# Attention values projected straight into token-major tiles, in a one-layer hybrid decoder on eight cores

### Which function is being tuned?

```python
ATT_GROUPS = ((128, 1), (512, 4), (2048, 16))   # (window, dilation) per head group
...
    hg_q, hg_f, hg_i, hg_og, att, gate_hg, gate_att = jnp.split(u @ w_in, points, axis=-1)
...
    qkv = att.reshape(B, S, N_ATT_GROUPS, 3, ATT_HEADS, ATT_HEAD_DIM)
    for g, (window, dilation) in enumerate(ATT_GROUPS):
        o, lse = _dilated_group(qkv[:, :, g, 0], qkv[:, :, g, 1], qkv[:, :, g, 2], window, dilation,
                                slopes[g * ATT_HEADS:(g + 1) * ATT_HEADS])
...
def _dilated_group(q, k, v, window, dilation, slopes):
...
    def to_blocks(a):                                    # position p = l*d + r -> (B, nb, BLK, d, H, E)
...
    o = jnp.einsum('bnrhqk,bnkrhe->bnqrhe', p, vband).reshape(B, Sp, H, E)[:, :S]
```

### What does the change do?

The v projection leaves the loop over token tiles. For each of the 16 value tiles of a block, 128 tokens of `xnT` (columns `t0`, `t0+d`, ...) are now the stationary operand and the 128 columns of the v weights are the moving one; 8 such products are accumulated into a quarter of a bank, and the bank, with four tiles, is evicted once into `va`. The transposes, the tile `vT` and its evictions are gone; banks are counted 12 to a block in place of 16 (with two banks from block 3 on, as before). The order tables of TensorE, ScalarE, VectorE and GpSimd are other ones.

```diff
     def proj_bank(n):
-        return (3, 2)[n % 2] if n >= KB * 16 else 3
+        return (3, 2)[n % 2] if n >= KB * 12 else 3
...
         def att_proj():
+            pe.wait_ge(s["xn1"], 32)
             for k in range(12):
-                for s_ in range(3):
+                d, units = geom(2 - k % 3)[:2]
+                for s_ in range(2):
                     for tt in range(4):
...
                         for kc in range(8):
-                            i = h.matmul(banks[B][:], lhsT=watt[s_][:, kc * 128:(kc + 1) * 128], rhs=xnT[:, kc, tsl(tt)], start=kc == 0, stop=kc == 7)
+                            i = h.matmul(banks[proj_bank(n)][:], lhsT=watt[s_][:, kc * 128:(kc + 1) * 128], rhs=xnT[:, kc, tsl(tt)],
+                                         start=kc == 0, stop=kc == 7)
...
+                pe.wait_ge(s["watt2"], 16 * (k + 1))
                 for u4 in range(4):
-                    n = 16 * k + 12 + u4
-                    bbf = banks[proj_bank(n)].bitcast(BF16)
-                    pe.wait_ge(s["aev"], 16 * k + 12)
+                    n = 12 * k + 8 + u4
                     proj_free(n)
                     for q4 in range(4):
-                        u = u4 * 4 + q4
-                        i = h.transpose(bbf[:, q4 * 128:(q4 + 1) * 128], vT[:, u * 128:(u + 1) * 128], ident)
-                    i.then_inc(s["apj"], 1)
-                    yield
+                        r, nk = units[4 * u4 + q4]
+                        t0 = nk * 128 * d + r
+                        for kc in range(8):
+                            i = h.matmul(banks[proj_bank(n)][:, q4 * 128:(q4 + 1) * 128], lhsT=xnT[:, kc, t0:t0 + 127 * d + 1:d],
+                                         rhs=watt[2][:, kc * 128:(kc + 1) * 128], start=kc == 0, stop=kc == 7)
+                        if q4 == 3:
+                            i.then_inc(s["apj"], 1)
+                        if q4 % 2 == 1:
+                            yield
...
-                for s_ in range(3):
-                    dst, sc = ((qR[b], 0.125), (kR[b], 1.0), (vT, 1.0))[s_]
+                for s_ in range(2):
+                    dst, sc = ((qR[b], 0.125), (kR[b], 1.0))[s_]
...
-                    h.activation(out=va[b][:, u4 * 4:(u4 + 1) * 4, :, 0:64],
-                                 in_=banks[proj_bank(n)].bitcast(BF16)[:, 0:512].rearrange("p (u a e) -> p u a e", u=4, a=2),
+                    h.activation(out=va[b][:, u4 * 4:(u4 + 1) * 4, :, 0:64], in_=banks[proj_bank(n)][:, :].rearrange("p (u a e) -> p u a e", u=4, a=2),
                                  func=AF.Copy).then_inc(s["aev"], 1)
```

More of the change, by code:

```diff
@@ L30 @@
 ORDER_PE = """
[L31 to L40, removed]
@@ L41 @@
-u2 q4 A q2 A q A q A u A2 u A u3 A u A3 u3 A u A2 u3 A u A2 u2 A43 B96 w4 c w2 c w2 c w2 c w2 c w2 c w2 c w2 c w4 c w
-c w g2 c2 w5 c w c w2 c w2 c w4 c w c w g3 c2 w4 c w2 c w2 c w2 c w4 c w c w g3 c2 w4 c w2 c w2 c g c g235 d g2 d g2
-d g2 d g3 d g3 d g d2 g5 d g d2 g4 d g3 d2 g4 d g d g2 d3 g2 d4 g d
+a8 f9 a8 f10 a4 f4 a4 f3 a3 f2 a f6 a4 f240 b f2 b f2 b2 f3 b f3 b f b f b f3 b f2 b f3 b2 f4 b f2 p2 b3 p2 v2 q2 v2
+p s2 v2 p v2 p s v2 q2 p s4 q s q p2 q v2 s2 q s q2 p2 q s4 p s v2 p q s2 p s v2 p q2 s5 v2 p2 v2 s2 p v2 s p q v p2
@@ new lines @@
+v s4 p2 s v2 q s2 p2 s v2 p2 q2 s4 v s p2 v p s2 p q s q v2 q2 s5 p2 q p s2 p v s v q v2 u s4 v s p2 v p s p s v s v
+u q v2 q s4 u p s p v2 u2 s2 q2 p s v2 u p q2 s4 q s p2 u2 q s2 p v s v p q2 s4 q s u p2 q s2 q s v p2 q v q s4 v s
+p2 u v p s2 p u s v2 q v u v s4 q s v p2 v s2 p2 s q3 s4 q s v p2 v s2 q s q p2 q s4 u s q u q v s2 q s q v q2 s4 q u
+s u v2 q s2 q s q3 s4 q s u q u q2 u2 q2 u2 q2 A u2 A q2 u2 A2 q2 u A2 u A u q2 u q2 u2 q u q u q2 u3 q u q3 u3 q u
+q3 u2 q9 u q2 u q u2 q u q7 A q2 u q2 u q u q u q3 u2 q2 u q4 u q2 u q2 u q u3 q4 u2 q2 u2 q3 u q u3 q5 u q u q u q2
@@ new lines @@
+u q2 u2 q u2 q3 u q u3 q3 u3 q u q3 u2 q9 u q4 u2 q u q u q4 A q8 u3 q2 u2 q2 u q u2 q3 u q2 u3 q u q5 u2 q u q u q4
+u3 q2 u q3 u q2 u2 q4 u q3 u3 q2 u q6 u3 q u q7 u3 q2 u q6 u q u2 q5 A2 u3 q2 u2 q2 u2 q u q u q2 u q u q3 u q3 u q3
+u2 q u q2 u q A u A u2 A u A2 q2 u q3 u3 q5 u q2 u A u A2 u A2 u2 A u2 A3 u3 A u A3 u A7 u3 A3 u A3 u A54 B90 w4 B3
+c2 w B3 w4 c w4 c2 w2 c2 w3 c w6 c2 w2 c w2 g c g w4 c2 w2 c2 w8 c w c w7 c2 w3 c2 w4 c2 w g2 c w2 c2 w4 c g2 c g2 c
+g c g3 c g234 d g2 d g2 d g d g5 d g d g d g d g8 d4 g3 d g2 d g4 d2 g3 d g d7
@@ L44 @@
 """
 ORDER_ACT = """
[L46 to L54, removed]
+a8 f a4 f a2 f2 a2 f a6 f2 a2 f21 02 f60 b38 p b2 p5 v3 p4 q p2 v2 q v s3 q p4 v q p2 q v2 s3 v3 p4 q v3 s p s p s q
@@ new lines @@
+v p3 v p3 v p3 s p s2 p2 v3 q p4 v3 p2 s q s2 p3 v p v2 p2 q v3 s3 q p4 v p q p v s3 u p v p u p4 v2 u s v s2 u q v3
+p q p3 v2 p2 v q s u s2 u p4 q p v3 q s3 u q p5 q p2 v s u s2 p2 v p4 v q s3 p3 v3 q p q s p2 s2 v3 q p4 q s3 u2 q p2
+q v3 q u s u s2 u v q v2 q2 s u s2 q u2 q u2 q u2 q u2 A q u2 A q u2 q u q u3 q u2 q u2 q u2 q u2 q u2 q t q t2 q t2
+q t q t2 u q u3 q t q t q t4 q t2 q3 u2 q u q u q4 u2 q u2 q u2 q u q u2 q u q u2 q u2 q u q u q A q u4 q u q u q u2
+q u4 q u2 q u2 q t q2 t2 q t2 q t2 q t3 q u2 q u2 q t4 q t2 q3 u2 q3 u2 q2 u2 q u2 q u2 q u q2 u3 q2 u2 q u2 q u q u
@@ L55 @@
+q2 u2 q2 u2 q u2 t q t3 q2 u2 q u2 t q u2 q t3 q2 u2 t q t q2 u t u q t3 q t2 u q2 u3 A q2 u4 q4 u q u q u q u3 q2 u2
+A u2 q u3 q u q u2 q3 A u2 A u4 A u4 A u2 A u2 A t5 A u2 t A20 t4 B2 t6 B28 c2 B2 c12 g c20 g c g c g c g c g2 c2 g81
+d50
 """
 ORDER_DVE = """
-0 a 0 a x5 a x3 a x8 f a f2 a2 f x3 a x5 f2 x8 f146 p2 f11 y8 f5 p f p2 y8 p f p2 f4 p f4 y8 f6 y8 s2 o v o s9 v p2
-s4 p s2 v s7 p2 v s4 p s2 v s7 p2 s4 p s9 v p2 s4 p s2 v s7 p2 v s4 p s2 v s7 p2 s2 v s2 p s9 p2 s4 p s2 v s7 p2 v s4
@@ L59 @@
[L59 to L62, removed]
+02 a2 x8 a2 f x8 a f a f2 a f x8 a f2 x8 f145 p2 f11 y6 f4 y2 f3 y2 f2 y6 f6 y8 f6 y8 p3 s2 v p s9 o p2 s v s3 p s9
+p2 v s4 v s8 p v s p2 s4 p s2 p s2 p s5 v o p s2 p s2 v p s5 p s4 v p2 s4 p v s9 p2 s2 v s2 p s9 p2 u s2 u s2 p s2 v
@@ L63 @@
+s7 u p2 u v u s4 v u s4 p s5 u p u2 p s2 v s2 p s9 u p2 u s4 v s6 p s3 u p2 u s2 u s2 p s4 u s5 v u p s4 p s7 p v p2
+s11 p v u2 s4 p s3 p s4 u2 v u s4 v s7 u3 s2 u12 A u3 A u25 t3 u2 t u2 t3 u t u59 t3 u2 t2 u2 t A t u t u43 t2 u8 t2
+u3 t u4 t2 u2 t u25 A u4 A u12 A u2 A u6 A u6 A u2 A2 t u4 A t2 A u2 A19 t2 B4 t3 B56 w2 B4 w8 z w z w z6 w2 g w6 z2
+w7 z6 w z w4 g z7 g5 z8 g159 k g k2 g k g k2 g k2 g2 k3 g2 k2 g4 k3 g k3 g5 k5 g3 k3 g5 k13
 """
 ORDER_POOL = """
-l14 a8 F f F7 f F6 h8 F f F4 b8 p b p b6 o3 b s8 p s o s7 p s8 p s8 p s o s7 p s8 p o s8 p s8 p s8 p s8 p s2 o s6 p
@@ L66 @@
-s8 p s7 p s5 o s2 p s7 o s7 A2 o3 A o12 A o12 A3 B2 A B2 w2 B4 G4 g G7 g G7 g G4 d16
+l14 a8 F2 f F5 f F8 f F4 h8 b16 o3 p s8 p s8 p s8 p o s2 p s6 p s8 p o s8 p s8 p s8 p o s7 p s9 o p s8 p s8 p o s7 p
+s7 o p s14 A2 o27 A6 B4 w2 B4 G8 g G3 g G7 g G4 d16
 """
@@ L268, in engine_streams @@
     acc = place("acc", [128, 2, S], F32, H0 + 32768)
-    vT = place("vT", [128, S], BF16, H0 + 49152)
     tmp = [place("tmp%d" % i, [128, 512], F32, H0 + 53248 + i * 2048) for i in range(2)]
@@ L498, in att_proj @@
         def att_proj():
+            pe.wait_ge(s["xn1"], 32)
             for k in range(12):
-                for s_ in range(3):
+                d, units = geom(2 - k % 3)[:2]
+                for s_ in range(2):
                     for tt in range(4):
-                        n = 16 * k + 4 * s_ + tt
-                        B = proj_bank(n)
+                        n = 12 * k + 4 * s_ + tt
                         pe.wait_ge(s["watt%d" % s_], 16 * (k + 1))
-                        pe.wait_ge(s["xn1"], 32)
                         proj_free(n)
                         for kc in range(8):
-                            i = h.matmul(banks[B][:], lhsT=watt[s_][:, kc * 128:(kc + 1) * 128], rhs=xnT[:, kc, tsl(tt)], start=kc == 0, stop=kc == 7)
+                            i = h.matmul(banks[proj_bank(n)][:], lhsT=watt[s_][:, kc * 128:(kc + 1) * 128], rhs=xnT[:, kc, tsl(tt)],
+                                         start=kc == 0, stop=kc == 7)
                             if kc == 7:
@@ L527, in proj_free @@
                 pe.wait_ge(s["res0"], 96)
-            elif n <= KB * 16:
+            elif n <= KB * 12:
                 pe.wait_ge(s["aev"], n)
-            elif n == KB * 16 + 1:
+            elif n == KB * 12 + 1:
                 pe.wait_ge(s["hln"], 32)
@@ L541, in att_units @@
                 d, units, nq, groups, gof, pcol = geom(g)
-                pe.wait_ge(s["aev"], 16 * (k + 1))
+                pe.wait_ge(s["aev"], 12 * (k + 1))
                 for what, x in plan[k][0]:
@@ L616, in merge_b @@
                 else:
-                    pe.wait_ge(s["aev"], 192)
+                    pe.wait_ge(s["aev"], 144)
                 pe.wait_ge(s["fy"], 24 + 2 * tt + 2)
@@ L1313, in load_att @@
                     if k:
-                        pool.wait_ge(s["apj"], 16 * (k - 1) + 4 * s_ + 4)
```

(1 more changed line is left out.)

### What did one profiled run look like?

The page is one execution under the profiler, slowest core; times in us unless marked ns, Lnnn a source line. Parts: engine busy times, 40 slices in busy tenths (PEclk is TensorE's granted clock), DMA queues, the critical chain, the costliest instruction groups (busy, mean ns, idle before and its releaser), DMA issues.

```text
span 1769.8 us, 25178 instructions; the slowest of 8 cores (1758.0 to 1769.8 us)
## 1 busy us (share of the span) xinstructions
PE 1658.1 (94%) x8360; PEld 763.0 (43%) x8524; DVE 769.3 (43%) x1250; ACT 619.7 (35%) x1043; POOL 201.4 (11%) x347
## 2 busy tenths in 40 slices
PE   6999999999978888799999997999999999999996
PEld 2444444444434444344444443444444444444444
DVE  4424213222656677546447465354541331232246
ACT  4310110111526666457566766222431001101132
POOL 3100100200313333200000000000010000001021
PEclk9999999999989999899999998999999999999999
DMA  8420420660230000121222110464015123204113
GB/s 230 71 45 11 66 45 16 99 104 1 96 125 7 13 1 13 21 44 37 37 40 40 33 28 11 75 169 119 1 17 85 25 36 54 36 1 84 24 48 143
DMA packets 29595, 95.13 MB, mean 54 GB/s; under 512 B 3232, under 2 KB 5408, under 8 KB 26912
## 3 DMA queue, kind: packets, MB, share of 16 engines
q0 software_dynamic: 23472, 65.19, 21.5%
q1 hardware_dynamic: 6000, 28.34, 4.2%
HBM read 133.52 MB, written 16.78 MB: 85 GB/s over the span
## 4 chain that ended last, share of the span: by engine, by line
PE 81%; DVE 5%; issue 5%; ACT 4%; DMA 3%; POOL 2%; DVEq 0%; ACTq 0%; POOLq 0%; another core or an unknown queue 0%
PE bank L350 16%; PE bank L338 16%; PE bank L377 15%; PE bank L508 13%; PE bank L609 3%; PE bank L588 3%; PE bank L634 3%; PE bank L399 2%; DMA s_wgu<-wgu 2%; PE bank L572 2%; PE bank L620 2%; PE bank L553 1%; PE bank L596 1%; DVE s_xnT L968 1%; PE bank L428 1%
## 5 line engine op out<-in xcount | busy, mean ns | idle before, releaser
L338 PE MATMUL bank<-s_xnT,s_wgu 128*128 128x512 bf16 x1381 | 333.4, 381 | 10.8 <-DMA s_wgu<-wgu 5.9
L711 ACT ACTIVATE s_sg<-bank 128x512 f32<-128x512 f32 x176 | 104.9, 597 | 669.4 <-PE bank L338 656.3
L350 PE MATMUL bank<-s_xnT,s_wgu 128*128 128x512 bf16 x1379 | 333.1, 381 | 3.8 <-DVE s_actT L990 2.3
L990 DVE TENSOR_TENSOR s_actT<-s_sg,bank 128x512 bf16<-128x512 f32 x176 | 120.8, 688 | 465.5 <-PE bank L350 451.7
L377 PE MATMUL bank<-s_actT,s_wd 128*128 128x512 bf16 (+1 forms) x1443 | 308.5, 369 | 4.8 <-DVE s_hT L1012 3.2
L508 PE MATMUL bank<-s_xnT,s_watt 128*128 128x512 bf16 x1118 | 271.5, 384 | 7.5 <-ACT s_vT L814 2.1
L338 PEld LDWEIGHTS bank<-s_xnT,s_wgu 128*128 128x128 bf16 x1408 | 137.5, 98 | 179.9 <-issue 16.6
L377 PEld LDWEIGHTS bank<-s_actT,s_wd 128*128 128x128 bf16 x1472 | 143.4, 98 | 162.9 <-issue 4.9
L350 PEld LDWEIGHTS bank<-s_xnT,s_wgu 128*128 128x128 bf16 x1408 | 138.5, 98 | 170.5 <-issue 6.8
L1012 DVE SCALAR_TENSOR_TENSOR s_hT<-bank,s_hT 128x512 f32<-128x512 f32 (+1 forms) x200 | 132.0, 668 | 149.4 <-PE bank L377 147.7
L508 PEld LDWEIGHTS bank<-s_xnT,s_watt 128*128 128x128 bf16 x1152 | 106.5, 99 | 129.9 <-issue 21.3
(11 more groups left out here) (141 smaller groups left out, 1421.4 us busy)
## 6 DMA issues: line engine op xcount, KB each, us to landing
s_wgu<-wgu POOLq DMA_DIRECT2D x44, 512.0 KB, 6.3
s_wd<-wd POOLq DMA_DIRECT2D x44, 256.0 KB, 12.2
s_watt<-watt POOLq DMA_DIRECT2D x36, 256.0 KB, 3.8
hsp<-s_hT SPq DMA_DIRECT2D x4, 2048.0 KB, 6.7
s_hT<-hsp SPq DMA_DIRECT2D x4, 2048.0 KB, 10.3
s_hT<-xT POOLq DMA_DIRECT2D x6, 1024.0 KB, 26.1
outT<-s_hT SPq DMA_DIRECT2D x6, 1024.0 KB, 5.1
s_whg<-whg POOLq DMA_DIRECT2D x8, 512.0 KB, 17.0
```

The costliest lines, as they stand in the source:

```text
L338: i = h.matmul(banks[gb][:], lhsT=w[:, kc * 128:(kc + 1) * 128], rhs=xnT[:, kc, tsl(tt)], start=kc == 0, stop=kc == 7)
L350: i = h.matmul(banks[ub][:], lhsT=w[:, (8 + kc) * 128:(9 + kc) * 128], rhs=xnT[:, kc, tsl(tt)], start=kc == 0, stop=kc == 7)
L711: h.activation(out=sg[f][n % 2][:], in_=banks[n % 2][:], func=AF.Silu).then_inc(s["silu%d" % f], 1)
L990: h.tensor_tensor(out=actT[f][:, j - FFN_GROUPS[gi][0], tsl(tt)], in0=sg[f][n % 2][:], in1=banks[2 + n % 2][:], op=ALU.mult).then_inc(s["h ...
```

### What were the times without the change?

| what | value |
| --- | --- |
| time, median of 3 runs | 1772.45 us (1767.47 to 1814.61) |
| profiled execution, time and span | 1771.48 us, 1769.8 us |
| spans of the eight cores | 1758.0 to 1769.8 us |
| mean granted TensorE clock of the cores | 0.982 to 0.986 |
| TensorE busy (PE) | 1658.1 us, 94% |
| weight loads (PEld), overlapped with PE | 763.0 us |
| VectorE, ScalarE, GpSimd busy | 769.3, 619.7, 201.4 us |
| share of the chain that ended last: PE, DVE, ACT, issue | 81%, 5%, 4%, 5% |
| TensorE busy in 530 to 620, 620 to 700, 700 to 800 us | 80.29, 70.60, 84.80 us |
| TensorE busy in 800 to 900, 900 to 1000, 1000 to 1070 us | 96.39, 98.44, 68.24 us |

### Did it help?

Run time went down by 3.6%.

The kernel became faster by 3.65%: the ratio to the kernel before is 0.9635, with a 95% interval of 0.9616 to 0.9654. The runs after took 1705.0 to 1706.4 us, those before 1767.5 to 1772.5 us, so about 65 us went.

What follows compares the result with a forecast made beforehand. TensorE was taken to bound the kernel where the change acts: 83 + 17 + 6 = 106 us go, 86 us come, and half of the net 20 us reaches the end, about 10 us less: 1764 us, range 1742 to 1808 us.

Steps and rivals of the forecast that it cites:

- a net 20 us from the value path: TensorE, value path: 83 + 17 + 6 = 106 us go and 86 us come; half of the net reaches the end.
- the chance of 0.07 for faster by over 2%: Whole kernel: chance of faster by over 2% 0.07, within 2% 0.73, slower by over 2% 0.20.
- the waits for vT and the turned tiles: TensorE waits for vT and evictions of the turned tiles, 2.9, 2.1 and 1.5 us, go mostly; counted as 6 us.
- 86 us for all 1536: TensorE, value products: 1536 added products of 128 columns, each with its own weight load, at 0.056 us a step.
- about 100 us: TensorE, value path: 384 removed products of 512 columns give back 83 us, 192 removed transposes 17.4 us.
- The way to the other side: Value products' weight loads, tokens 4 or 16 apart, 1024 pairs: step doubles to 0.112 us, 57 us more, near 1820 us.

### Why was the prediction wrong?

**The main cause is the order tables, not the value path.** The old value path, transposes and all, took 1715.6 to 1718.7 us once the tables of after had their entries in the mixer moved to fit it, 0.9703 of before: 53 us less, against the 65 us of the whole change, with no change of the value path. The new value path under the old tables, with only the surplus entries struck out, took 1757.0 to 1759.5 us: 13 us. That 53 and 13 come near 65 us is a check of the sizes and no exact split, since the refitted tables are not those of after. That path and tables pay only together is ruled out: the old path under the tables of after as they are gained just 14 us, because it waited 29.5 us for its evictions there, and with the entries moved to fit these waits were 4.6 us and the gain 53 us.

**The step that failed.** The prediction counted a net 20 us from the value path, let half of it reach the end "since streams interleave and the new tables may lose some", and came to 10 us. The tables had no term of their own, only a discount. Measured, the path brought 13 us, and the term left out, a better order, about 53 us. The forecast of 1764 us is close to what the path gives alone (1759 us), but the forecast was for the whole change, and the chance of 0.07 for faster by over 2% had no mechanism behind it at all.

**The rows to read were there.** TensorE was busy for 94% of the span before; on a core with complete records 97.3 us were idle, 61.5 us in the old path with fitted tables and 57.2 us in after. The longest waits in the mixer were not those of the value path. The merge of branch A waited 11.2 us for ScalarE, 10.5 us of it at once: from 1081.6 to 1092.5 us ScalarE worked through 16 activations of the end of attention, which stand in a row in its table (`t16`) ahead of the merge's (timeline of core 1: the last of them, and the product that waited).

```profile
1091.91 0.63 ACT L855 ACTIVATE s_fin<-s_fin 64x512 f32<-64x512 f32 x1
...
1094.60 3.57 PE L588 MATMUL bank<-s_xnT,s_wmA 128*128 128x512 bf16 x8 [10.51 <-ACT s_sA L864]
```

The recurrence waited 9.0 us for its state on VectorE. Waits for vT and the turned tiles were 10.1 us in all. The new path under the old tables left the first two at 11.2 and 10.6 us; the old path under fitted tables had them at 0.9 and 1.4 us. An idle time in which other streams have work ready is what another order can use, so a change that makes four order tables anew needs a term for it; the prediction put it at nothing but the waits for vT and the turned tiles. From merge B to the end, where not one instruction of the change lies, 628.8 us became 619.2 us in after and 619.0 us in the old path with fitted tables, 619.4 us in the old path under the tables of after, and stayed at 629.3 us with the new path under the old tables.

**What was right: the sizes on the value path.** The prediction took 0.056 us for a product of 128 columns with its own weight load, by the step of the transposes, and 86 us for all 1536. Bursts of after show 0.056 us a step, and the group is busy for 96.9 us with its drains. It expected the 512-column products and transposes to give back about 100 us, so 14 us less of TensorE's work; busy time of the whole group went from 293.2 to 280.5 us, 12.7 us less. The path's gain at the end, 13 us, lies between the 10 us forecast and the net of 20 us.

**The way to the other side did not come.** It was that weight loads with tokens 4 or 16 apart might double the step to 0.112 us and cost 57 us. With tokens 16 apart a load's record is 148 ns and the step 0.062 us; with tokens 4 apart 113 ns and 0.056 us; side by side 98 ns and 0.056 us. Only the four blocks at distance 16 pay, 512 products times 6 ns, or 3 us. The Trainium skill (SBUF — State Buffer, section "Door 1: The DMA port swizzle") says that accesses that cross into a new 16-byte line pay a penalty, while consecutive accesses to the same line, two or more, run at full bandwidth. The traces agree in kind: at distance 16 every bf16 element lies in a line of its own, and the record grows by half; at distance 4 two elements share a line, which by the page is enough for full bandwidth, yet the record grows by 15 ns. The step of 0.056 us does not show it: by their records the loads run while earlier products are under way.

**The clock, a second price of waiting.** Where TensorE waited again and again, its granted clock fell. Before, on core 0, the stretch around 732 us reads (timeline: start, length, and in brackets the wait ahead with its releaser):

```profile
724.02 1.90 PE L508 MATMUL bank<-s_xnT,s_watt 128*128 128x512 bf16 x8
...
732.25 0.38 PE L520 MATMUL bank<-s_cstb,s_vT 128*128 128x128 bf16 x4 [2.10 <-ACT s_vT L814]
733.48 0.52 PE L452 MATMUL bank<-s_cstb,s_kg 128*128 128x128 bf16 x4 [0.85 <-DVE s_y_hg L1103]
...
738.96 0.71 PE L553 MATMUL bank<-s_qR,s_kR 64*128 64x256 bf16 x4 [0.94 <-ACT s_vaug L824]
...
747.52 3.42 PE L508 MATMUL bank<-s_xnT,s_watt 128*128 128x512 bf16 x8 [0.25 <-ACT s_qR L814]
```

Eight products of 512 columns that took 1.90 us took 3.42 us after that series of waits: TensorE was at its lower level of 1.2 GHz instead of 2.4 GHz, and the mean granted clock from 720 to 760 us was 0.83. The mean clock of core 1 was 0.984 before, 0.995 in the old path with fitted tables and 0.996 after. So part of the fall in busy time (20.2 us in after, 17.0 us in the old path with fitted tables, which does the same work as before) is work done at the higher level. An estimate from the granted clocks of core 1: in the eight stretches of 80 us from 480 to 1120 us, what is missing from a clock of 1.00, times the length, sums to 22 us before, 6 us in the old path with fitted tables and 5 us after (stretches without a row above stood at 1.00). It is an upper estimate, since part of the lower level fell into waits. So up to 16 of the 53 us that the order brought came by way of the clock, beside the 35.8 us less of idle time on core 1. No run changed the clock alone.

**What stays open.** Which of the moved entries matter most was not tried one by one. The price of the value path was 13 us under the old tables, 11 us between after and the old path with fitted tables, and 3 us between the two paths refitted in the same way; the refitted new path took 1713.3 to 1715.6 us, 9 us more than with after's own tables, which makes the last figure the weakest.

### What carries over to other kernels?

When a change replaces the order of work along with the work, price the order by itself: read the idle time of the bounding engine, by releaser, in every stretch that the new order covers, and where its clock was granted at the lower level. Here the order took 35.8 of 97.3 us of idle time and 17.0 us of busy time with it, so the idle time tells where to look and is not yet a forecast. A stretch without changed instructions shows the effect of the order bare. To split the two, run the new work under the old order and the old work under an order fitted to it; the old work under an order made for other work mostly measures the misfit. A row of the same shape elsewhere in the trace, here the transposes, was a sound price for the new small products: 0.056 us in both.

### What did the runs show that was not expected?

- Weight loads of 128 columns read with a stride are slower by record, 98 ns side by side, 113 ns 4 apart and 148 ns 16 apart, but overlap so well with products of 128 columns that the step is 0.056, 0.056 and 0.062 us.
- The same instructions in another order differ by 53 us of 1770 us. The old path under a table that was made for the new one had 29.5 us of waits for its evictions, and under the refitted one 4.6 us.
